# Seven block products instead of eight in three of eight chunk pairs of the gate and up projections

## The diff under test

The loop's pass takes gate and up together, by pairs of row chunks: a load brings two row chunks of gate and the same of up. Plain pairs ("P") take eight block products. Pairs 3, 5 and 7 ("S") take seven, in Winograd's form of Strassen's scheme on the 2 by 2 blocks (two token tiles by two row chunks; two row chunks by gate and up). Their sums of activation blocks are made once before the loop (GpSimd, ScalarE, VectorE), and their sums of weights on VectorE in each pass. The activation is multiplied by rstd before the loop, so that results and sums need no scaling. The results are combined from six partial sums and the plain products' sums when the panel ends. The loop has 30 units of varied size a pass and six slots (two more in other buffers); its last pass is written out behind the loop. The activation of the panel before is turned behind the first pair. The rows of b_pgate and g_final are loaded after the loop.

```diff
-PER_LOOP = 24
+QUADS = KC // 2
+QUAD_KINDS = "PPSPSPSP"
+QUAD_UNITS = [4 if kind == "S" else 2 for kind in QUAD_KINDS]
+QUAD_AT = [sum(QUAD_UNITS[:i]) for i in range(QUADS + 1)]
+DOWN_AT = QUAD_AT[QUADS]
+PER_LOOP = DOWN_AT + 8
+LOOP_SLOTS = 6
+S_QUADS = [i for i in range(QUADS) if QUAD_KINDS[i] == "S"]
+S_FIRST, S_LAST = S_QUADS[0], S_QUADS[-1]
...
+RB1_AT = FFN0 + 6
+NORMAL_AT = [RB1_AT + 1 + i // 2 for i in range(QUADS)]
+A_AT = [max(RB1_AT + 2 + i, FFN0 + 2 * i + 3) for i in range(QUADS - 1)] + [LOOP0 - 1]
+S_AT = {i: RB1_AT + 4 + n for n, i in enumerate(S_QUADS)}
...
+        P1, P5, P2, P3, P4, SPARE, P7, P6 = ps
+        DOWN_BANKS = [(P1, P5), (P7, P6), (P1, P5), (P7, P6)]
+        ACT_BANKS = (P1, P5)
...
+        def source_of(m):
+
+            if not in_loop(m):
+                return w_raw[:, (m // 2) % RAW, 2 * (m % 2):2 * (m % 2) + 2]
+            kind, i, unit = loop_unit(m)
+            raw = w_raw[:, i % RAW]
+            if kind == "S":
+                return (raw[:, 0:4:3], raw[:, 2:3], w_sum[:, 0:2], w_sum[:, 2:4])[unit]
+            return raw[:, 2 * unit:2 * unit + 2]
+
+        def tiles_of(m):
+
+            one = in_loop(m) and loop_unit(m)[0] == "S" and loop_unit(m)[2] == 1
+            hi, lo = slot_of(m)
+            return (hi[:, 0:1], lo[:, 0:1]) if one else (hi, lo)
...
+            def join_x(i):
+
+                pool.wait_ge(nT_ready, 4 + i // 2 + 1)
+                nc.gpsimd.tensor_tensor(x_norm(i), nT_hi[:, 2 * i:2 * i + 2].bitcast(F32), nT_lo[:, 2 * i:2 * i + 2].bitcast(F32),
+                                        ALU.add).then_inc(x_joined, 1)
+
+            def x_sums(n, i):
+
+                pool.wait_ge(x_normal, i + 1)
+                if n >= 2:
+                    pool.wait_ge(s_ready, n - 1)
+                x, out_s = x_norm(i), s_raw(n)
+                a11, a12, a21, a22 = x[:, 0, 0:P], x[:, 1, 0:P], x[:, 0, P:T], x[:, 1, P:T]
+                nc.gpsimd.tensor_tensor(out_s[:, 0], a21, a22, ALU.add).then_inc(s_step, 1)
+                nc.gpsimd.tensor_tensor(out_s[:, 2], a11, a21, ALU.subtract).then_inc(s_step, 1)
+                pool.wait_ge(s_step, 4 * n + 1)
+                nc.gpsimd.tensor_tensor(out_s[:, 1], out_s[:, 0], a11, ALU.subtract).then_inc(s_step, 1)
+                pool.wait_ge(s_step, 4 * n + 3)
+                nc.gpsimd.tensor_tensor(out_s[:, 3], a12, out_s[:, 1], ALU.subtract).then_inc(s_step, 1)
...
+            def a_hi(i):
+
+                sc.wait_ge(x_normal, i + 1)
+                if i < QUADS - 1:
+                    sc.wait_ge(half_done, FFN0 + 2 * i + 2)
+                nc.scalar.activation(a_parts(i)[0], x_norm(i), ACT.Copy).then_inc(a_hi_ready, 1)
+
+            def s_hi(n):
+
+                sc.wait_ge(s_step, 4 * n + 4)
+                nc.scalar.activation(s_parts(n)[0], s_raw(n), ACT.Copy).then_inc(s_hi_ready, 1)
...
+                    if t == QUAD_AT[S_LAST + 1]:
+                        sc.wait_ge(half_done, LOOP0 + t + PER_LOOP * it)
+                        nc.scalar.activation(p1_sum, P1[:, :], ACT.Copy).then_inc(product_copied, 1)
+                        nc.scalar.activation(p5_sum, P5[:, :], ACT.Copy).then_inc(product_copied, 1)
+                    if t == DOWN_AT:
+                        sc.wait_ge(combined, 3 + 8 * it)
+                        nc.scalar.activation(swish[:, 0], swish[:, 0], ACT.Silu).then_inc(swish_ready, 1)
+                    if t == DOWN_AT + 2:
+                        sc.wait_ge(combined, 5 + 8 * it)
+                        nc.scalar.activation(swish[:, 1], swish[:, 1], ACT.Silu).then_inc(swish_ready, 1)
...
+            def weight_sums(at, e, i, it=0):
+
+                n = len(S_QUADS) * e + S_QUADS.index(i)
+                done = 3 * len(S_QUADS) * it
+                raw = w_raw[:, i % RAW]
+                if at == 0:
+                    ve.wait_ge(quad_ready[i % RAW], 32 * (2 + 2 * e + i // 4 + 1) + 64 * it)
+                    if n:
+                        ve.wait_ge(lo_ready, lo_count(LOOP0 + PER_LOOP * ((n - 1) // len(S_QUADS)) + QUAD_AT[S_QUADS[(n - 1) % len(S_QUADS)]] + 3, it))
+                    else:
+                        ve.wait_ge(a_ready, 4)
+                        ve.wait_ge(s_step, 4 * len([q for q in S_QUADS if q < 4]))
+                    nc.vector.tensor_tensor(w_sum[:, 0:2], raw[:, 1:3], raw[:, 0:2], ALU.subtract).then_inc(w_sum_ready, 1)
+                else:
+                    ve.wait_ge(w_sum_ready, 3 * n + 1 + done)
+                    nc.vector.tensor_tensor(w_sum[:, 2], raw[:, 2], w_sum[:, 0], ALU.subtract).then_inc(w_sum_ready, 1)
+                    ve.wait_ge(w_sum_ready, 3 * n + 2 + done)
+                    nc.vector.tensor_tensor(w_sum[:, 3], raw[:, 3], w_sum[:, 2], ALU.subtract).then_inc(w_sum_ready, 1)
+
+            def combine(dst, a, b):
+                nc.vector.tensor_tensor(dst, a, b, ALU.add).then_inc(combined, 1)
...
+                    if t == QUAD_AT[S_LAST + 1] + 1:
+                        ve.wait_ge(product_copied, 2 + 2 * it)
+                        combine(u2_sum, p1_sum, P6[:, :])
+                        ve.wait_ge(combined, 1 + 8 * it)
+                        combine(u3_sum, u2_sum, P7[:, :])
+                    if t == DOWN_AT:
+                        ve.wait_ge(half_done, LOOP0 + t + PER_LOOP * it)
+                        combine(swish[:, 0], p1_sum, P2[:, :])
+                        ve.wait_ge(combined, 3 + 8 * it)
+                        combine(p1_sum, p5_sum, P3[:, :])
+                        combine(swish[:, 1], u3_sum, P4[:, :])
+                        combine(act[:, 1], u3_sum, SPARE[:, :])
+                    if t == DOWN_AT + 1:
+                        ve.wait_ge(combined, 6 + 8 * it)
+                        combine(act[:, 0], u2_sum, p1_sum)
+                        combine(act[:, 1], act[:, 1], p5_sum)
+                    if t == DOWN_AT + 3:
+                        ve.wait_ge(combined, 8 + 8 * it)
+                        ve.wait_ge(swish_ready, 4 + 2 * it)
+                        for tile in range(TT):
+                            ins = nc.vector.tensor_tensor(act[:, tile], act[:, tile], swish[:, tile], ALU.mult)
+                        ins.then_inc(act_ready, 1)
+                    if t in (DOWN_AT + 2, DOWN_AT + 4, DOWN_AT + 6):
+                        add_down((t - DOWN_AT) // 2 - 1, it)
...
+            def block_product(bank, x, w, first, last):
+
+                nc.tensor.matmul(bank[:, :], x[0], w[0], start=first, stop=False)
+                nc.tensor.matmul(bank[:, :], x[0], w[1], start=False, stop=False)
+                return nc.tensor.matmul(bank[:, :], x[1], w[0], start=False, stop=last)
+
+            def x_block(i, t, k):
+                a_hi, a_lo = a_parts(i)
+                tok = slice(t * P, (t + 1) * P)
+                return a_hi[:, k, tok], a_lo[:, k, tok]
+
+            def unit_tile(m, f):
+                hi, lo = slot_of(m)
+                return hi[:, f], lo[:, f]
+
+            def seven_products(i, it):
+
+                at = LOOP0 + QUAD_AT[i]
+                s_hi, s_lo = s_parts(S_QUADS.index(i))
+                s1, s2, s3, s4 = ((s_hi[:, k], s_lo[:, k]) for k in range(4))
+                first, last = i == S_FIRST, i == S_LAST
+                pe.wait_ge(a_ready, i + 1)
+                pe.wait_ge(s_ready, S_QUADS.index(i) + 1)
+                arrived(at, it)
+                if first:
+                    pe.wait_ge(actT_ready, it + 1)
+                block_product(P1, x_block(i, 0, 0), unit_tile(at, 0), first, last)
+                block_product(P2, x_block(i, 0, 1), unit_tile(at, 1), False, False).then_inc(half_done, 1)
+                arrived(at + 1, it)
+                block_product(P3, s4, unit_tile(at + 1, 0), False, False).then_inc(half_done, 1)
+                arrived(at + 2, it)
+                block_product(P5, s1, unit_tile(at + 2, 0), first, last)
+                if first:
+                    pe.wait_ge(down_read, 8 + 8 * it)
+                block_product(P7, s3, unit_tile(at + 2, 1), first, last).then_inc(half_done, 1)
+                arrived(at + 3, it)
+                block_product(P6, s2, unit_tile(at + 3, 0), first, last)
+                block_product(P4, x_block(i, 1, 1), unit_tile(at + 3, 1), False, False).then_inc(half_done, 1)
+
+            def eight_products(i, it):
+
+                at = LOOP0 + QUAD_AT[i]
+                pe.wait_ge(a_ready, i + 1)
+                if i == 0:
+                    pe.wait_ge(down_read, 6 + 8 * it)
+                for k in range(2):
+                    arrived(at + k, it)
+                    for f in range(2):
+                        up = f != k
+                        for t in range(TT):
+                            bank = ((P2, P4), (P3, SPARE))[up][t]
+                            first = k == 0 and i == 0
+                            ins = block_product(bank, x_block(i, t, k), unit_tile(at + k, f), first, i == QUADS - 1 and k == 1)
```

(215 more changed lines are left out.)

117 lines of the change are left out of this document (78 added, 39 removed).

## The computation

```python
D_MODEL, SEQ, D_FF = 2048, 256, 5632

def rmsnorm(x, g):
    y = x * lax.rsqrt(jnp.mean(x * x, axis=-1, keepdims=True) + EPS)
    return y * g

def layer(x, p, ...):
    h = x
    ...                                      # z = rmsnorm(h) @ w_in, attention, convolution
    h = h + jnp.concatenate([o_attn, o_conv], axis=-1) @ w_out
    f = rmsnorm(h, g_ffn)
    h = h + (jax.nn.silu(f @ w_gate) * (f @ w_up)) @ w_down
    gte = jax.nn.sigmoid(rmsnorm(h, g_ple) @ w_pgate + b_pgate)
    h = h + (p @ w_ple) * gte
    return rmsnorm(h, g_final)
```

## The kernel as it stood

| | value |
|---|---|
| median of the timed runs | 1187.49 us |
| the profiled execution's own time | 1187.32 us |
| its span in the profile | 1185.5 us |
| TensorE matmuls busy | 1173.7 us (99%) |
| VectorE busy | 723.8 us (61%) |
| ScalarE busy | 554.6 us (47%) |
| GpSimd busy | 111.0 us (9%) |
| share of TensorE in the chain that ended last | 93% |
| memory traffic | 223.25 MB, mean 188 GB/s |

### One profiled run, no edit

One profiled execution on the slowest core, in us unless ns is written; L12 is line 12 of the kernel. 1 busy time (PEld: TensorE's weight loads), 2 busy tenths in 40 slices (PEclk: granted clock), 3 DMA queues, 4 the chain that ended last, 5 costly groups with the idle time before them and its releaser, 6 DMA issues.

```text
span 1185.5 us, 15597 instructions
## 1 busy us (share of the span) xinstructions
PE 1173.7 (99%) x5734; PEld 992.0 (84%) x5734; DVE 723.8 (61%) x965; ACT 554.6 (47%) x699; POOL 111.0 (9%) x66
## 2 busy tenths in 40 slices
PE   9999999999999999999999999999999999999996
PEld 8889989988888888888888888888888888888886
DVE  6589757768664556464646555464646555567674
ACT  6544465456554434444343434434443434456552
POOL 0212454344000000000000000000000000000111
PEclk9999999999999999999999999999999999999999
DMA  9655555545557555565555555655656555554541
GB/s 343 203 181 178 186 168 178 177 143 177 189 187 263 177 198 192 180 208 178 192 197 180 189 198 178 202 186 185 205 177 199 190 180 196 191 180 176 188 167 71
DMA packets 111703, 223.25 MB, mean 188 GB/s; under 512 B 3786, under 2 KB 5010, under 8 KB 111409
## 3 DMA queue, kind: packets, MB, share of 16 engines
q1 hardware_dynamic: 111200, 222.08, 56.3%
q10 hardware_dynamic: 464, 0.66, 0.2%
HBM read 220.63 MB, written 2.10 MB: 188 GB/s over the span
## 4 chain that ended last, share of the span: by engine, by line
PE 93%; issue 1%; ACT 1%; DVE 1%; DMA 1%; POOL 1%; SPq 0%; POOLq 0%; DVEq 0%; ACTq 0%
PE ps L1105 27%; PE ps L1103 27%; PE ps L1104 27%; PE ps L1135 3%; PE ps L1136 3%; PE ps L1137 3%; PE ps L1145 1%; DMA arena<-in_p 1%; ACT w_hi L492 1%; ACT nT_hi L524 0%; PE ps L1112 0%; PE ps L1292 0%; DVE w_lo L749 0%; PE ps L1360 0%; PE ps L1362 0%
## 5 line engine op out<-in xcount | busy, mean ns | idle before, releaser
L749 DVE TENSOR_TENSOR w_lo<-w_raw,w_hi 128x1024 fp32r<-128x1024 f32 x370 | 458.7, 1241 | 431.3 <-ACT w_hi L492 431.1
L492 ACT ACTIVATE w_hi<-w_raw 128x1024 fp32r<-128x1024 f32 x406 | 430.2, 1060 | 587.2 <-PE ps L1105 531.4
L1103 PE MATMUL ps<-w_hi,nT_hi 128*128 128x512 f32 x984 | 386.3, 393 | 0.0
L1105 PE MATMUL ps<-w_hi,nT_lo 128*128 128x512 f32 x984 | 383.2, 389 | 0.0
L1104 PE MATMUL ps<-w_lo,nT_hi 128*128 128x512 f32 x984 | 382.9, 389 | 0.0
L1105 PEld LDWEIGHTS ps<-w_hi,nT_lo 128*128 128x128 f32 x984 | 184.7, 188 | 38.7
L1104 PEld LDWEIGHTS ps<-w_lo,nT_hi 128*128 128x128 f32 x984 | 184.8, 188 | 37.7
L1103 PEld LDWEIGHTS ps<-w_hi,nT_hi 128*128 128x128 f32 x984 | 184.8, 188 | 37.7
L1103 PE MATMUL ps<-w_hi,oT_hi 128*128 128x512 f32 x480 | 187.9, 392 | 0.0
L1105 PE MATMUL ps<-w_hi,oT_lo 128*128 128x512 f32 x480 | 186.9, 389 | 0.0
L1104 PE MATMUL ps<-w_lo,oT_hi 128*128 128x512 f32 x480 | 186.8, 389 | 0.0
(11 more groups left out here) (164 smaller groups left out, 598.0 us busy)
## 6 DMA issues: line engine op xcount, KB each, us to landing
w_raw<-in_w_gate SPq DMA_DIRECT2D x44, 1024.0 KB, 5.1
w_raw<-in_w_up SPq DMA_DIRECT2D x44, 1024.0 KB, 5.1
w_raw<-in_w_down SPq DMA_DIRECT2D x44, 1024.0 KB, 5.0
w_raw<-in_w_in SPq DMA_DIRECT2D x32, 1024.0 KB, 5.1
w_raw<-in_w_out SPq DMA_DIRECT2D x16, 1024.0 KB, 5.0
w_raw<-in_w_pgate SPq DMA_DIRECT2D x16, 1024.0 KB, 5.0
w_raw<-in_w_in SPq DMA_DIRECT2D x14, 512.0 KB, 9.9
w_raw<-in_w_ple SPq DMA_DIRECT2D x2, 1024.0 KB, 5.4
```

What stands on the lines that cost most here:

```text
L492: nc.scalar.activation(slot_of(m)[0], w_raw[:, (m // 2) % RAW, rows], ACT.Copy).then_inc(hi_ready, 1)
L749: nc.vector.tensor_tensor(lo, w_raw[:, (m // 2) % RAW, rows], hi.bitcast(F32), ALU.subtract).then_inc(lo_ready, 1)
L1103: nc.tensor.matmul(banks[t][:, :], x_hi[:, k, rows], w_hi[:, s, k], start=start, stop=False)
L1105: ins = nc.tensor.matmul(banks[t][:, :], x_lo[:, k, rows], w_hi[:, s, k], start=False, stop=stop)
```

## A guess before measuring

The prediction took TensorE to bound the kernel where the change acts: 1187.5 us less 20.4 us for 90 matmuls, plus 2 us for preparation and the first panel, gives 1169 us, range 1165.5 to 1175.5.

## Measured

Run time went down by 1.4%.

The changed kernel takes 1170.36 us (median of 4 runs, 1169.12 to 1171.52), after 1187.27 us before (4 runs): a ratio of 0.9858, 95% interval 0.9841 to 0.9875, so 16.9 us or 1.4% faster. The profiled execution took 1169.63 us, with a span of 1167.8 us (1185.5 before).

A forecast was written before the change was run, and what follows sets the result against it.

The forecast's parts named there:

- 90 matmuls less at 0.227 us each: Panel loop, TensorE: seven block products for eight save nine matmuls a panel, 90 in ten panels, 20.4 us, all on the path.
- VectorE has room for the sums and combinations: Panel loop: VectorE's about 56.3 us and ScalarE's about 34 fit into 64.3 us; TensorE stalls at most tenths of a microsecond.
- 56.3 us a pass from single durations: VectorE's work in one panel, added up from the rows' durations: about 56.3 us, after 36.8 us before the change.
- six slots instead of four: Panel loop: the added slots let VectorE and ScalarE run ahead of the short units of the seven products; no separate size.
- Turned behind the first pair of row chunks: Panel loop: the next activation is turned behind the first pair, and the plain second pair covers its split; no separate size.
- Preparing the normalised activation and its sums: Before the loop: preparing the activation's sums once adds some 12 us to VectorE, where its splits leave it half idle.
- I allow 1 to 2 us there and for the first panel: Before the loop and in the first panel: time allowed for preparing the activation's sums, 1 to 2 us, entered as 2.

## Review

### Why the prediction was right, and one term too small

The main cause of the outcome: TensorE has nine matmuls less in each of ten passes, and it was and stays the engine that sets the time. A pass went from 66.19 to 64.15 us, 2.04 us, which is nine starts of 0.227 us. When TensorE was given the work of an eighth block product again in each of those pairs (one of the seven computed twice), with all the sums, splits and combinations of the change left in, a pass took 66.20 us again and the kernel 1189.8 us, 2.8 us more than before the change.

The prediction's steps, one by one:

- 90 matmuls less at 0.227 us each, 20.4 us, all on the path: right. From the first turning of the activation (its transposition on TensorE, once in each pass) to the last the trace has 20.4 us less.
- VectorE has room for the sums and combinations, and TensorE stalls at most a few tenths of a microsecond a pass: right. In the steady passes TensorE did not wait at all. VectorE has more room than forecast: I added 56.3 us a pass from single durations; the trace has 53.0, because records that stand back to back overlap by about 0.08 us. With the sums of weights computed twice VectorE worked 59.5 us of 64.16 and TensorE still did not wait in the steady passes. That six slots instead of four are needed for this, as I gave as a reason, was not tested.
- Turned behind the first pair of row chunks, the activation's split is covered by the plain second pair: right. Turned one pair later, TensorE waited 3.0 us in each pass and the kernel took 1217.4 us.
- Preparing the normalised activation and its sums adds some 12 us to VectorE before the loop: right as a sum. In the 40 us before the loop it was busy 32.2 us instead of 19.9.
- "I allow 1 to 2 us there and for the first panel": too small, the term that was mis-sized. The first turning came 3.1 us later: 0.5 us for new matmuls that spread rstd, which I had not counted, and 2.6 us (2.45 us idle by the record) in which TensorE was ready and the first activation stood behind parts of the normalised activation, sums of weights and a split in VectorE's order. With the sums of weights computed twice this stall was 4.8 us. I had judged VectorE's load by its average in that stretch; what counted was what stood last in its queue. With the activation moved ahead of that work the stall went, but 1.4 us of waiting turned up behind it: 1.0 us net, in a kernel of 1168.6 us.

The sum forecast a saving of 20.4 - 2 = 18.4 us. The spans of the two profiles differ by 17.7 us: 20.4 - 3.1, and 0.4 us more at the very end: from the last turning to the issue of the last store both kernels take 129.6 us, and from there to the end of the span it is 5.3 us before and 4.9 after. What shortened this end is not known. The medians differ by 16.9 us. The four runs of the changed kernel stand in two pairs, 1169.1 and 1169.6, 1171.1 and 1171.5 us; the profiled one is of the faster pair. The clock is the likely reason: in the kernel with the eighth product's work the same stall of 2.45 us came with a granted clock of 0.62 over 4 us and a first pass 1.7 us longer than the others; in the profile of the changed kernel the clock stayed at 1.00. That the slower pair had this is only argued: no trace of those runs was kept, and their mean clocks over the whole execution (0.997 and 0.996, after 0.998 and 0.997 in the faster pair) point that way but are rounded too coarsely to show it.

### What to carry to other kernels

Here, where TensorE is busy all the time and each matmul has a fixed price, Strassen's seven products paid just the matmuls that they save, less what their preparation cost once. I expect this elsewhere as long as the vector engine's added sums fit into the shortened pass and it stays ahead of TensorE where many of its operations stand together. Add its work up by distances between starts, and test the margin by doing the added work twice. Look separately at the seam where the preparation meets the loop; an average over the stretch hides what stands last in the queue. A short wait of TensorE in every pass may cost more than itself, since the clock can fall behind it: 3.0 us of waiting a pass came to 5.1 here.

### What the runs showed of the hardware

TensorE's granted clock fell at stalls of some 3 us. With the activation turned one pair later TensorE stalled 3.0 us in each of ten passes. Behind the one that was looked at closely, of 2.91 us, the starts of 128x512 matmuls lay 0.43 us apart for seven matmuls or so, with a mean granted clock of 0.61 over 4 us: the lower of the two levels, 1.2 GHz, for most of it. On the mean of nine passes this cost 2.1 us beside the stall. Behind a stall of 4.8 us the clock was 0.50 for 4 us and cost 2.6 us more. With a stall of 2.45 us it happened in one profile, where it cost 1.7 us, and not in another; behind one of 1.42 us the clock stayed at 1.00. The stalls of 2.45 us and more all stand right beside the turning, eight small matmuls of about 1 us together, and the one of 1.42 us does not. Whether this light work counts for the clock no run here separates. The Trainium skill, TensorE: Matmul & The Clock Gate, section "Wait — 56ns, not 53.3ns?", gives start-to-start times of 426.7 ns for 512 columns at the low clock, and the 0.43 us here agrees; for the full clock it gives 215.7 ns, where twelve matmuls take 2.72 us here, 227 ns each. The measurement decides: the price of a float32r matmul was taken from the rows.

While GpSimd made its sums, instructions of VectorE took longer. From 350 to 389 us GpSimd was busy 16.4 us, and VectorE's splits of 1024 columns took 1350 ns on the mean of 13; in the kernel before, with GpSimd all but idle in this stretch, 1225 ns on the mean of 14. Single rows show where it comes from. GpSimd works from 356.90 to 360.43 us:

```profile
356.90 3.53 POOL L578 TENSOR_TENSOR arena<-nT_hi,nT_lo 128x512 f32<-128x512 f32 x2
```

The splits that start within this time take 1.90 and 1.42 us, the next one behind it 1.23:

```profile
357.38 1.90 DVE L955 TENSOR_TENSOR w_lo<-w_raw,w_hi 128x1024 fp32r<-128x1024 f32 x1 [1.22 <-ACT w_hi L664]
360.10 1.42 DVE L955 TENSOR_TENSOR w_lo<-w_raw,w_hi 128x1024 fp32r<-128x1024 f32 x1 [0.82 <-ACT w_hi L664]
362.82 1.23 DVE L955 TENSOR_TENSOR w_lo<-w_raw,w_hi 128x1024 fp32r<-128x1024 f32 x1 [1.30 <-ACT w_hi L664]
```

The Trainium skill, GPSIMD Engine Reference, section "1. Specifications", says that the two share their SBUF interfaces and contend for instructions of VectorE with two SBUF inputs, which these are; the trace agrees.
